# Late modulation products of a two-block transformer moved from TensorE to VectorE

**Profile.** One profiled execution on the slowest core, in us unless ns is written; L12 is line 12 of the kernel. 1 busy time (PEld: TensorE's weight loads), 2 busy tenths in 40 slices (PEclk: granted clock), 3 DMA queues, 4 the chain that ended last, 5 costly groups with the idle time before them and its releaser, 6 DMA issues.

```text
span 2319.5 us, 37632 instructions
## 1 busy us (share of the span) xinstructions
PE 2245.4 (97%) x14735; PEld 1808.7 (78%) x14735; DVE 884.9 (38%) x1535; ACT 792.1 (34%) x1253; POOL 1024.6 (44%) x473
## 2 busy tenths in 40 slices
PE   6999999999999999999999999999999999899999
PEld 4788877777778888878877888887888887658999
DVE  3566466665531211254362131124122113765312
ACT  3445344333332222222223223223222322554444
POOL 1446622423634444434443444443444444305888
PEclk9999999999999999999999999999999999999999
DMA  7234465445524322324333422222422322203555
GB/s 278 82 109 138 145 234 194 167 160 196 199 98 158 100 91 91 98 91 163 110 118 105 150 92 95 94 92 80 169 95 91 97 93 91 79 19 101 191 183 188
DMA packets 84731, 297.16 MB, mean 128 GB/s; under 512 B 8960, under 2 KB 11392, under 8 KB 84224
## 3 DMA queue, kind: packets, MB, share of 16 engines
q1 hardware_dynamic: 84464, 295.05, 37.8%
q10 hardware_dynamic: 144, 0.34, 0.1%
HBM read 294.31 MB, written 1.05 MB: 127 GB/s over the span
## 4 chain that ended last, share of the span: by engine, by line
issue 56%; POOL 22%; PE 19%; DVE 2%; POOLq 1%; ACT 0%; DVEq 0%; ACTq 0%
POOL w_lo L553 22%; PE bank L578 3%; PE bank L579 3%; PE bank L582 3%; PE bank L622 2%; PE bank L1507 1%; PE bank L1518 1%; PE bank L1443 1%; PE bank L1012 1%; PE bank L1490 1%; DVE gdn_outer L1857 0%; PE bank L1530 0%; PE bank L1434 0%; PE bank L1541 0%; POOLq L558 0%
## 5 line engine op out<-in xcount | busy, mean ns | idle before, releaser
L553 POOL TENSOR_TENSOR w_lo<-w_raw,w_hi 128x1024 fp32r<-128x1024 f32 x383 | 932.4, 2438 | 1093.9 <-ACT w_hi L818 1092.8
L578 PE MATMUL bank<-n_hi,w_lo 128*128 128x512 f32 (+1 forms) x2216 | 789.0, 356 | 14.6 <-POOL w_lo L553 8.9
L582 PE MATMUL bank<-n_lo,w_hi 128*128 128x512 f32 (+1 forms) x2216 | 782.8, 353 | 3.3 <-DVE n_lo L899 2.3
L579 PE MATMUL bank<-n_hi,w_hi 128*128 128x512 f32 (+1 forms) x2216 | 782.4, 353 | 0.0
L818 ACT CAST w_hi<-w_raw 128x1024 fp32r<-128x1024 f32 x383 | 401.1, 1049 | 750.2 <-PE bank L582 731.9
L578 PEld LDWEIGHTS bank<-n_hi,w_lo 128*128 128x128 f32 x2216 | 416.7, 188 | 95.0 <-issue 20.8
L582 PEld LDWEIGHTS bank<-n_lo,w_hi 128*128 128x128 f32 x2216 | 416.7, 188 | 70.7 <-DVE n_lo L899 4.0
L579 PEld LDWEIGHTS bank<-n_hi,w_hi 128*128 128x128 f32 x2216 | 416.8, 188 | 63.1
L2260 DVE TENSOR_TENSOR prod<-silu,bank 128x512 f32<-128x512 f32 (+1 forms) x88 | 54.6, 622 | 719.6 <-PE bank L582 712.4
L578 PE MATMUL bank<-g_hi,w_lo 128*128 128x512 f32 (+1 forms) x768 | 283.2, 369 | 1.4 <-DVE g_lo L2251 1.4
L579 PE MATMUL bank<-g_hi,w_hi 128*128 128x512 f32 (+1 forms) x768 | 282.9, 368 | 0.0
(11 more groups left out here) (377 smaller groups left out, 1952.1 us busy)
## 6 DMA issues: line engine op xcount, KB each, us to landing
w_raw<-in_stream SPq DMA_DIRECT2D x383, 512.0 KB, 3.5
late<-in_modstream SPq DMA_DIRECT2D x56, 512.0 KB, 4.6
mod_raw<-in_modstream SPq DMA_DIRECT2D x48, 512.0 KB, 5.8
w_raw<-in_modstream SPq DMA_DIRECT2D x48, 512.0 KB, 5.5
first_mods<-in_modstream SPq DMA_DIRECT2D x8, 1024.0 KB, 14.2
h<-in_tokens SPq DMA_DIRECT2D x2, 1024.0 KB, 6.4
consts<-in_consts SPq DMA_DIRECT2D x1, 1152.0 KB, 13.6
h<-in_ctx SPq DMA_DIRECT2D x1, 1024.0 KB, 8.4
```

Source lines behind the costliest of these rows:

```text
L553: nc.gpsimd.tensor_tensor(w_lo[:, slot, :], w_raw[:, slot, :], w_hi[:, slot, :].bitcast(F32), ALU.subtract).then_inc(w_lo_ready, 1)
L578: nc.tensor.matmul(out_ap, wl, hi, start=start, stop=False)
L579: nc.tensor.matmul(out_ap, wh, hi, start=False, stop=False)
L582: return nc.tensor.matmul(out_ap, wh, lo, start=False, stop=stop)
```

**Starting point.**

- median of 3 runs: 2324.81 us (2321.02 to 2325.53)
- profiled execution, its own time: 2321.26 us
- its span in the trace: 2319.5 us
- mean granted TensorE clock: 0.994 of full
- TensorE matmul busy: 2245.4 us, 97%
- VectorE busy: 884.9 us, 38%
- ScalarE busy: 792.1 us, 34%
- GpSimd busy: 1024.6 us, 44%

**Reference program.**

```python
def adaln_chunks(cond, w_mod, b_mod):
    m = jax.nn.silu(cond) @ w_mod + b_mod
    return jnp.split(m[:, None, :], N_MOD, axis=-1)
...
        mx = adaln_chunks(c, w_mod[i], b_mod[i])
        mc = adaln_chunks(c_ctx[None], w_mod[i], b_mod[i])
...
        h_x = h_x + 0.5 * mx[2] * ffn1(pre(h_x, g_norm[i, 0], mx[0], mx[1]))
```

**Change tried.** The sum over the 1,024 features is split in two. VectorE multiplies each part by the conditioning vector's column (one scalar per partition) and adds it into `mod_sum`, for both vectors, inside the feed-forward and sc stages: one part after a hidden tile. TensorE then sums a finished group over the 128 partitions with a column of ones, in the norm that follows. The ring of the late parts shrinks from 9 to 4, their loads are spread over the stream, filler matmuls (`IDLE`) are put in the norms, and VectorE's loop over the two halves of a feed-forward is unrolled.

```diff
-RECUR_RING, LATE_RING = 6, 9
+RECUR_RING, LATE_RING = 6, 4
-LATE_OUT = {10: 1, 11: 1, 12: 1, 13: 1}
-LATE_END = (3, 4, 3)
-LATE_TURNS = {("ffn", 0): (0, 0, 2, None), ("sc", 0): (4, 4, 3, 7), ("ffn", 1): (5, 0, 7, 8), ("ffn", 2): (5, 4, 0, 9), ("mla", 0): (4, 4, 0, 10)}
-IDLE = {("ffn", 2): (0, 0, 1), ("mla", 0): (0, 0, 1), ("ffn", 3): (4, 1, 1)}
+LATE_TURNS = {("sc", 0): 7, ("ffn", 1): 8, ("ffn", 2): 9, ("mla", 0): 10}
+IDLE = {("ffn", 0): (0, 0, 2), ("sc", 0): (1, 2, 1), ("ffn", 1): (1, 2, 1), ("ffn", 2): (1, 1, 1), ("mla", 0): (1, 1, 1), ("ffn", 3): (4, 1, 1)}
...
+    FFN_PARTS = {0: [list(range(1, 9))] * 2, 1: [list(range(1, 9))] * 2, 2: [[2, 4, 6, 8]] * 2, 3: [[], []]}
+    SC_PARTS = 2
...
+        at = IN_LOADS + RING
+        for q in range(LATE_RING, MOD_END - MOD_LATE):
+            stream_loads(sp, at, late_due[q - LATE_RING] + 8)
+            at = late_due[q - LATE_RING] + 8
             load_late(sp, q)
...
+    def late_parts(dve, n):
+        for q in range(late_next[0], late_next[0] + n):
...
+            for c in range(2):
+                to, by = mod_sum[:, c, half_ * CHUNK:(half_ + 1) * CHUNK], cond[:, 1, k, c:c + 1]
+                if k == 0:
+                    ins = nc.vector.tensor_scalar(to, room, by, None, ALU.mult)
+                else:
+                    ins = nc.vector.scalar_tensor_tensor(to, room, by, to, ALU.mult, ALU.add)
+            ins.then_inc(mod_used, 1)
...
+    def late_sums(pe, g):
+        pe.wait_ge(mod_used, min(MOD_PARTS * (g + 1), MOD_END))
+        pe.wait_ge(mod_copied, MOD_BLOCKS + g - 1)
+        for q in range(4 if g < MOD_GROUPS - 1 else 2):
+            for c in range(2):
+                last = nc.tensor.matmul(bank[MOD_BANK][32 * q:32 * q + 32, :], col(Cols.SEL + 7 - c, 32),
+                                        mod_sum[:, c, 512 * q:512 * (q + 1)], start=(c == 0), stop=(c == 1))
+        last.then_inc(mod_summed, 1)
...
     def pe_norm(pe, key, m, width, name, summed=True):
-        late_parts(pe, parts[0])
+        if turned is not None:
+            late_sums(pe, turned)
         if summed:
             keep_busy_until(pe, idle[0], GROUPS_BEFORE[key])
             norm_sum(pe, m, width)
-        late_parts(pe, parts[1])
         keep_busy_until(pe, idle[1], GROUPS_BEFORE[key])
         norm_spread(pe, m, width)
...
-        late_parts(pe, parts[2])
         keep_busy_until(pe, idle[2], GROUPS_BEFORE[key])
...
     def dve_ffn(dve, n):
-        with dve.Fori(0, 2) as half:
+        for half in range(2):
...
                 if f:
                     low(f - 1)
+                if f in FFN_PARTS[n][half]:
+                    late_parts(dve, 1)
...
     def dve_sc(dve):
             if ct:
                 low(ct - 1)
+            late_parts(dve, SC_PARTS)
         low(KT - 1)
```

More of the change, by code:

```diff
@@ L285, in two_block_kernel @@
             late = s2("late", [P, LATE_RING, CHUNK])
+            mod_sum = s2("mod_sum", [P, 2, MOD_COLS])
         with Scope() as s2:
@@ L376, in two_block_kernel @@
     mod_ready = sem("mod_ready")
+    mod_summed = sem("mod_summed")
     sq_ready = sem("sq_ready")
@@ L451, in load_block @@
                 .then_inc(mod_full[2 * b + kh], 16)
+    FFN_PARTS = {0: [list(range(1, 9))] * 2, 1: [list(range(1, 9))] * 2, 2: [[2, 4, 6, 8]] * 2, 3: [[], []]}
+    SC_PARTS = 2
+    late_due = []
+    for n_, first_ in ((0, CH_FFN[0]), (None, CH_SC), (1, CH_FFN[1]), (2, CH_FFN[2])):
+        if n_ is None:
+            late_due += [first_ + 3 * ct + 6 for ct in range(KT) for _ in range(SC_PARTS)]
+        else:
+            late_due += [first_ + half_ * (N_FFN // 2) + 2 * f + 3 for half_ in range(2) for f in FFN_PARTS[n_][half_]]
+    assert len(late_due) == MOD_END - MOD_LATE
     def load_late(sp, q):
@@ L511, in sp_program @@
         sp.wait_ge(d_o, 8)
-        for q in range(7):
+        for q in range(LATE_RING):
             load_late(sp, q)
-        stream_loads(sp, IN_LOADS + RING, CH_OUT + 10)
-        sp.wait_ge(y_lo_ready, 8)
-        for q in (7, 8):
+        at = IN_LOADS + RING
+        for q in range(LATE_RING, MOD_END - MOD_LATE):
+            stream_loads(sp, at, late_due[q - LATE_RING] + 8)
+            at = late_due[q - LATE_RING] + 8
             load_late(sp, q)
[L518 to L547, removed]
         stream_loads(sp, at, N_STREAM)
@@ L634, in mod_turn @@
         last.then_inc(mod_turned, 1)
[L636 to L641, removed]
+    RECUR_LAST = MOD_LATE // MOD_PARTS - 1
+    late_next = [0]
+    def late_parts(dve, n):
+        for q in range(late_next[0], late_next[0] + n):
+            g, k, half_ = mod_where(MOD_LATE + q)
+            room, full, count = mod_buffer(MOD_LATE + q)
+            dve.wait_ge(full, count)
+            if k == 0:
+                dve.wait_ge(mod_copied, MOD_BLOCKS + g - 1)
+            else:
+                dve.wait_ge(mod_used, MOD_LATE + q - 1 + (g == MOD_GROUPS - 1))
+            for c in range(2):
+                to, by = mod_sum[:, c, half_ * CHUNK:(half_ + 1) * CHUNK], cond[:, 1, k, c:c + 1]
+                if k == 0:
+                    ins = nc.vector.tensor_scalar(to, room, by, None, ALU.mult)
+                else:
+                    ins = nc.vector.scalar_tensor_tensor(to, room, by, to, ALU.mult, ALU.add)
+            ins.then_inc(mod_used, 1)
+        late_next[0] += n
+    def late_sums(pe, g):
[6 more added lines that the diff above has]
+        last.then_inc(mod_summed, 1)
     def act_mod_copy(act, g):
-        act.wait_ge(mod_used, min(MOD_PARTS * (g + 1), MOD_END))
+        if g > RECUR_LAST:
+            act.wait_ge(mod_summed, g - RECUR_LAST)
+        else:
+            act.wait_ge(mod_used, MOD_PARTS * (g + 1))
         act.wait_ge(mod_turned, MOD_BLOCKS + g - 1)
@@ L763, in pe_norm @@
     def pe_norm(pe, key, m, width, name, summed=True):
-        parts = LATE_TURNS.get(name, (0, 0, 0, None))
+        turned = LATE_TURNS.get(name)
         idle = IDLE.get(name, (0, 0, 0))
-        late_parts(pe, parts[0])
+        if turned is not None:
+            late_sums(pe, turned)
         if summed:
@@ L770, in pe_norm @@
             norm_sum(pe, m, width)
-        late_parts(pe, parts[1])
         keep_busy_until(pe, idle[1], GROUPS_BEFORE[key])
         norm_spread(pe, m, width)
-        if parts[3] is not None:
+        if turned is not None:
             pe.wait_ge(groups_read, GROUPS_BEFORE[key])
-            mod_turn(pe, parts[3], turn_bank(key))
-        late_parts(pe, parts[2])
+            mod_turn(pe, turned, turn_bank(key))
         keep_busy_until(pe, idle[2], GROUPS_BEFORE[key])
@@ L1384, in two_block_kernel @@
     assert m == MOD_LATE
-    RECUR_LAST = MOD_LATE // MOD_PARTS - 1
     def b4(b):
@@ L1997, in before @@
                 pe.wait_ge(o_n, 3)
-            late_parts(pe, LATE_OUT.get(k, 0))
             if 2 <= k <= 3:
@@ L2028, in pe_out @@
                lambda g, k: (y_hi[:, k, :], y_lo[:, k, :]), L, before=before)
-        late_parts(pe, LATE_END[0])
         keep_busy_until(pe, 2, GROUPS_BEFORE["ffn", 0, 0])
@@ L2039, in pe_out @@
         last.then_inc(sum_ready, 2)
-        late_parts(pe, LATE_END[1])
         norm_spread(pe, 1, L, FINAL_BANK)
-        late_parts(pe, LATE_END[2])
         keep_busy_until(pe, 2, GROUPS_BEFORE["ffn", 0, 0])
@@ L2156, in pe_ffn @@
         pe_norm(pe, key, m, w, ("ffn", n), summed=n > 0)
-        turned = LATE_TURNS.get(("ffn", n), (None,))[-1]
+        turned = LATE_TURNS.get(("ffn", n))
         operands = pe_operands(pe, i)
@@ L2186, in act_ffn @@
         g0 = GROUPS_BEFORE[key]
-        act_norm(act, i, m, w, LATE_TURNS.get(("ffn", n), (None,))[-1])
-        if n == 0:
-            act_mod_copy(act, RECUR_LAST + 1)
+        act_norm(act, i, m, w, LATE_TURNS.get(("ffn", n)))
         with act.Fori(0, 2) as half:
@@ L2243, in dve_ffn, with low @@
         squares = n < 3
-        steps = SQUARE_STEPS if squares else 0
-        before = dve_count[0]
-        with dve.Fori(0, 2) as half:
-            dve_loop[0] = half * steps
-            def low(f):
+        for half in range(2):
+            def low(f, half=half):
                 dve.wait_ge(hid_hi, half * HALF + (hid0 + f + 1))
@@ L2266, in dve_ffn @@
                 dve_residual(dve, key, 2 * HALF, gate, w, d, half * MARKS, half * HALF_GROUPS, squares)
-        dve_loop[0] = 0
-        assert dve_count[0] - before == steps
-        dve_count[0] += steps
     def pe_sc(pe):
@@ L2295, in act_sc @@
         g0 = GROUPS_BEFORE["sc"]
-        act_norm(act, i, m, T)
+        act_norm(act, i, m, T, RECUR_LAST + 1)
         def high(ct):
```

**After the run.** Run time went up by 0.61%.

The kernel after takes 2337.52 us (median of 4, 2335.83 to 2339.61) against 2322.91 us for the kernel before in the same comparison: ratio 1.0061, 95% interval 1.0046 to 1.0076, about 14.6 us slower. The profiled execution took 2337.21 us, its span is 2335.4 us.

A forecast was written before the change was run, and what follows sets the result against it. TensorE was taken to set the pace in the feed-forward and short-convolution stages. Output stage -7.6, norms -2.7 and last convolution tile +5.5 gave -4.8 us: 2319.5 us, range 2310 to 2329.

The forecast's parts named there:

- strongest way to the slow side: Slower end, about 2331 us, slower given 0.11: sums 0.24 us each, thinner norms losing the clock, convolution stall 10 us.
- 4.2 to 6.6 us of stall at the last convolution tile, +5.5 with its clock: Last convolution tile: VectorE's two parts delay tile 7's low half; TensorE stands 4.2 to 6.6 us, clock may halve: +5.5 us.
- the late loads: Loads moved to stages where the DMA queues are a third full; the forecast gave this move no effect.
- All three go: -7.6 us: Output stage: parts inside the product 3.9 us, after it 1.9 us, ahead of the feed-forward norm's spread 1.9 us, all saved.
- the four parts inside the product: Output stage: four TensorE modulation parts on the path cost about 0.98 us each, 3.9 us in all, to be saved.
- the parts behind the product and ahead of the spread: Output stage: twelve instructions after the product cost most of 1.9 us, those ahead of the norm's spread another 1.9 us.
- Net over four norms: about -2.7 us: Norms between stages: late products leave, new sums and a filler matmul overrun by about 1.4 us three times; net -2.7 us.
- VectorE can take the products almost free: Feed-forward and short-convolution stages: TensorE sets the pace, VectorE is mostly idle and can take the modulation products almost free.

**Why the prediction was wrong.**

The forecast was 2319.5 us, 4.8 us faster; the kernel became 14.6 us slower. The main cause, shown by runs, is two losses. TensorE's loop code is fetched a second time because of where it now lies: 8.9 us came back when only its place was changed. And VectorE's last parts of the convolution stand ahead of an operand that TensorE waits for: 7.5 us came back when they were put behind it, 5.9 us of them at that place. With both losses taken away the kernel takes 2322.4 us, the same as the kernel before (ratio 1.0001, 0.9991 to 1.0010). The second loss was in the forecast. What failed in it is the first loss, which had no term, and the gain of 7.6 us in the out stage, which never came.

**Missing from the sum: the place of the code.** The prediction counted work and waits, and had no term for the instructions themselves. The change takes 140 matmul records (14,735 to 14,595) out of TensorE's program, and all its loops move. On the instruction queue the kernel before has 93 packets (1.52 MB) and the kernel after 110. Where the second half of feed-forward 0 begins TensorE stands 1.99 us, and 1.90 and 3.15 us in feed-forward 3, with nothing in the profile to release it, and runs at half clock (1.2 GHz, granted 0.50) afterwards: 3.7 and 7.2 us by the matmuls. The packets stand in just these two halves: nine between 829.4 and 1003.5 us, where the kernel before has none. Adding nothing but waits that are already satisfied, so that the loops lie elsewhere, brought 93 packets, no gaps and 2328.6 us. The counter-test, the kernel before with such waits ahead of its start, brought 130 packets, packets in all four second halves, and 8.9 us more. The sum of 3.7 and 7.2 us is that of one execution: in two other kernels that were the change with a small edit, the gap at feed-forward 0 was 1.3 and 1.5 us, the clock stayed full, and 1.7 us were lost there. The forecast's strongest way to the slow side (costly sums, a longer convolution stall, a lost clock) did not have this either.

**"4.2 to 6.6 us of stall at the last convolution tile, +5.5 with its clock": right.** TensorE waited 4.09 us and lost 5.9 us with the slow clock behind. Putting the two parts behind the low half of tile 7 removed the wait. The four operations took 4.95 us, and VectorE stood idle for 2.00 us ahead of them, until the last part's load had landed; the forecast gave the late loads nothing. In the trace this idle time has little weight, because a GpSimd subtraction ran from 1167.10 to 1169.53 us and by the other rows would have held the first operation about as long. No run tried the load earlier.

**"All three go: -7.6 us" in the out stage: wrong, it became +1.1 us.** The step that failed is the claim that the four parts inside the product lay on the path, 3.9 us. Already before, TensorE waited 1.73 us behind them for VectorE to release a bank, so work taken off ahead of that wait could win nothing unless the release came sooner; it only makes the wait longer. The parts took 4.6 us off TensorE, by the matmuls, and the wait grew from 1.73 to 8.75 us: the stage is set by VectorE's queue of gains, gates and squares. The release came 1.1 us later (615.61 instead of 614.48 us), although VectorE began its queue 1.1 us sooner, since that queue became 2.3 us longer (18.6 to 20.9 us). In the trace the weight chunks no longer come late: GpSimd subtracts without a pause, and a square of 0.42 us takes 2.5 us beside it. Then the clock is at 1.2 GHz (granted 0.50) for 10 us, part of it in the wait, and 2.7 us more are lost. What was forecast for the rest, 3.7 us from the parts behind the product and ahead of the spread, came: 3.9 us. So the stage stands at +2.3 +2.7 -3.9 = +1.1 us.

With both losses taken away, sixteen filler matmuls of 14.4 us in all, put where the parts had been, cost 2.2 us between the medians and let VectorE finish its queue in 12.3 us: 9.5 us of them fitted into the old wait and the faster queue, so it was VectorE and not TensorE that had set the pace. Taking eight of its eleven small operations out of the queue won only 1.1 us, which is inside the spread of the runs. That a late chunk had been of use to VectorE before is read from the trace alone; no run put the late loads back.

The Trainium skill's page "SBUF — State Buffer", section "SBUF: two separate sides", says that VectorE and GpSimd share one port pair as a lock: a GpSimd operation, or a VectorE operation with two SBUF inputs, that starts first holds it for the whole instruction, while the other waits. The trace agrees: the 2.52 us square that started at 608.71 us ended 0.3 us behind the subtraction of 608.61 us (2.34 us).

**"Net over four norms: about -2.7 us": right.** The norms ahead of feed-forward 1 and attention became 2.2 us shorter each, those ahead of the convolution and feed-forward 2 became 1.3 and 1.1 us longer: -2.0 us. Sixteen of the new sums took 1.95 us, as long as the sixteen products that stood ahead of the convolution's sum of squares before; what overran there was the filler matmul behind them (1.13 us).

**"VectorE can take the products almost free": right inside the feed-forwards, with the size off.** One operation took 2.12 us on average, where 1.15 us had been reckoned from a 512-column row without interference; in the out stage and the convolution the longer operations are those beside a GpSimd subtraction, and the average fits that. The trace shows no wait of TensorE inside a feed-forward that came of it.

In sum: -4.8 as forecast; +8.7 for the out stage (from -7.6 to +1.1); +10.9 for the two places where code was fetched again; about +1 in attention, while the other small differences cancel. That makes 15.8, and the two spans differ by 15.9.

What stays open: why two of the four loops that were fetched again in the counter-test showed no gap, and exactly which places in the code are safe. A kernel with a shorter VectorE queue in the out stage (the context's squares moved elsewhere) was not tried.

**What to carry to other kernels.**

When work is taken off an engine, ask first whether that engine waits for another just behind it: if it does, taking work off ahead of the wait wins nothing until the release itself comes sooner. Here the wait of 1.73 us became one of 8.75 us. When operations move onto another engine's queue, look for the last operand of the stage and keep the new work behind it. And when a loop's code is long, compare the instruction packets before and after every edit, since gaps marked "issue" at a loop's second pass belong to no term of work.

**What the runs showed of the hardware that was not expected.**

- Code position has a price. With the same work, the kernel before took 2322.2 or 2331.1 us, and the kernel after 2328.6 or 2337.5 us, according to where TensorE's loops lay: 93 packets on the instruction queue in the faster ones, 130 and 110 in the slower ones.
- A fetch of a loop for the second time does not always show: with 130 packets all four loops were fetched again and two had gaps, 1.43 and 2.80 us. And a gap does not always take the clock with it: behind 1.99 us the granted clock fell to 0.50 and 3.7 us were lost, behind 1.3 to 1.5 us at the same place it stayed full and 1.7 us were lost.
- A weight stream that runs without pause is not all gain: one small VectorE operation beside GpSimd's subtractions took 2.5 us instead of 0.42 us.
- TensorE's clock was at 1.2 GHz (granted 0.50) for 10 us in and behind a wait of 8.75 us. The Trainium skill's page "TensorE: Matmul & The Clock Gate", section "Part 1: The HAM clock gate", lists 1.2 and 2.4 GHz as the two states of this gate. The stretches here, at 0.50 and 1.00, agree.
